# First weight slab loaded in quarters between x rows, two pooling sums moved into the first gate block, and separate cells for the last unit's partial sums

**Profile.** One profiled execution on the slowest core, in us unless ns is written; L12 is line 12 of the kernel. 1 busy time (PEld: TensorE's weight loads), 2 busy tenths in 40 slices (PEclk: granted clock), 3 DMA queues, 4 the chain that ended last, 5 costly groups with the idle time before them and its releaser, 6 DMA issues.

```text
span 900.2 us, 14507 instructions; the slowest of 8 cores (896.3 to 900.2 us)
## 1 busy us (share of the span) xinstructions
PE 875.1 (97%) x4888; PEld 447.7 (50%) x4888; DVE 438.6 (49%) x715; ACT 261.0 (29%) x515; POOL 128.3 (14%) x242
## 2 busy tenths in 40 slices
PE   4999999999999999999999999999999999999996
PEld 2544566654664566456644444444444444444443
DVE  4689565657435322433267664565651331232146
ACT  4563533223322123012226614332231011101123
POOL 4535112002100000100022001120120000000002
PEclk9999999999999999999999999999999999999999
DMA  8984842749709824943695994353774844352504
GB/s 208 219 167 78 118 75 38 127 98 157 129 24 180 171 34 84 166 92 68 110 173 171 214 203 72 59 90 44 132 114 62 135 88 68 55 113 47 94 24 164
DMA packets 57116, 100.50 MB, mean 112 GB/s; under 512 B 41538, under 2 KB 42178, under 8 KB 49748
## 3 DMA queue, kind: packets, MB, share of 16 engines
q0 software_dynamic: 10336, 66.75, 43.5%
q1 hardware_dynamic: 46564, 32.63, 15.3%
q10 hardware_dynamic: 144, 0.20, 0.1%
HBM read 139.36 MB, written 11.53 MB: 168 GB/s over the span
## 4 chain that ended last, share of the span: by engine, by line
PE 91%; DMA 4%; DVE 2%; issue 1%; ACT 1%; POOL 0%; DVEq 0%; POOLq 0%; ACTq 0%; SPq 0%
PE ps L422 87%; DMA ring<-w_f 1%; DMA ring<-w_a 1%; DVE R L319 1%; DMA R<-R 1%; PE ps L765 1%; PE ps L829 1%; DVE R L323 1%; DMA xres<-xm 0%; PE ps L407 0%; PE ps L746 0%; PE ps L766 0%; ACT R L315 0%; PE ps L540 0%; PE ps L723 0%
## 5 line engine op out<-in xcount | busy, mean ns | idle before, releaser
L422 PE MATMUL ps<-hT,ring 128*128 128x368 bf16 (+2 forms) x2720 | 506.5, 343 | 3.0 <-DVE qeZ L323 1.1
L422 PEld LDWEIGHTS ps<-hT,ring 128*128 128x128 bf16 x2720 | 260.5, 98 | 230.3 <-issue 7.9
L313 ACT ACTIVATE sgt<-ps 128x368 f32<-128x368 f32 (+2 forms) x207 | 109.6, 530 | 432.7 <-PE ps L422 381.2
L422 PE MATMUL ps<-ring,R 128*128 128x512 bf16 (+2 forms) x1028 | 222.5, 377 | 0.0
L319 DVE TENSOR_TENSOR R<-ps,sgt 128x368 bf16<-128x368 f32 (+1 forms) x110 | 66.1, 601 | 237.1 <-PE ps L422 229.7
L422 PEld LDWEIGHTS ps<-ring,R 128*128 128x128 bf16 (+1 forms) x1028 | 101.3, 99 | 118.3 <-issue 1.2
L319 DVE TENSOR_TENSOR xres<-xres,ps 128x512 f32<-128x512 f32 (+2 forms) x103 | 69.7, 680 | 66.2 <-PE ps L422 66.0
L422 PE MATMUL ps<-R,ring 128*128 128x368 bf16 (+1 forms) x320 | 70.6, 343 | 0.0
L315 ACT ACTIVATE R<-xres 128x1024 bf16<-128x1024 f32 (+3 forms) x45 | 45.8, 1018 | 83.3 <-DVE xres L323 43.4
L186 POOL DMA_DIRECT2D ring<-w_f x34 | 18.6, 549 | 294.4 <-PE ps L422 292.8
L422 PE MATMUL ps<-ring,hT 128*128 128x512 bf16 (+1 forms) x272 | 60.3, 379 | 0.0
(11 more groups left out here) (113 smaller groups left out, 443.9 us busy)
## 6 DMA issues: line engine op xcount, KB each, us to landing
ring<-w_f POOLq DMA_DIRECT2D x30, 1024.0 KB, 11.9
ring<-w_a POOLq DMA_DIRECT2D x24, 1024.0 KB, 12.3
y_p<-xres SPq DMA_DIRECT2D x15, 512.0 KB, 2.8
xres<-xp POOLq DMA_DIRECT2D x8, 512.0 KB, 12.3
R<-xp SPq DMA_DIRECT2D x8, 512.0 KB, 6.6
xres<-xp SPq DMA_DIRECT2D x8, 512.0 KB, 31.2
ring<-w_f POOLq DMA_DIRECT2D x4, 768.0 KB, 11.9
R<-sgla SPq DMA_DIRECT2D x2, 1024.0 KB, 10.6
```

What stands on the lines that cost most here:

```text
L313: T.op('act', lambda e: e.activation(out=out, in_=in_, func=func, scale=scale, bias=bias), reads=rd, writes=wr)
L422: return [(lambda e, k=k: e.matmul(out, lhsT=lw(k), rhs=rx(k), start=(k == 0), stop=(k == K - 1))) for k in range(K)]
```

**Timings so far.**

| what | value |
|---|---|
| time, median of 3 runs | 901.42 us (901.03 to 901.44) |
| the profiled execution: its own time, and its span on the slowest core | 901.29 us, 900.2 us |
| spans of the 8 cores | 896.3 to 900.2 us |
| granted TensorE clock | 0.998 to 0.999 of full speed |
| TensorE matmul busy | 875.1 us, 97% of the span |
| VectorE, ScalarE, GpSimd busy | 49%, 29%, 14% |
| chain that ended last, TensorE's share | 91% |

**Reference program.**

```python
h = rmsnorm(x, g_mix)                     # D_MODEL = 1024
u, q, k, v, og, zr, ga, gb = split(h @ w_in)
# branch A: pooling mixer, 4 channel groups of 128, trailing windows 2/4/8/16
outs[g] = window_sum(u_g, w) / count - u_g
y_a = ((pooled @ w_pool_group) * pool_scale) @ w_pool_proj
# branch B: gated linear attention, 4 heads, per-head norm, silu(og) gate
y_b = gla(q, k, v, decay(zr)) @ w_gla_proj
x = x + (sigmoid(ga) * y_a + sigmoid(gb) * y_b) @ w_out
x = x + swiglu(rmsnorm(x, g_ffn))         # D_FF = 2816
y = rmsnorm(x, g_final)
```

**Modification.** The first slab is loaded as four column quarters. The second quarter is issued right after the first, the third after x unit 2, the fourth after x unit 3; x units 3 and 4, the second slab and the constants move in the issue order. The projection of the first three units is done a quarter (two of the eight k steps) at a time across three PSUM banks, and the twelve filler matmuls become three groups of three. The scaling of the later units moves one step back, so that squares run three units ahead of the transposes. The history columns of the sample rows are written to a scratch tile by ScalarE and copied into place by GpSimd. The window sums of block B, groups 2 and 3, leave the output gate projection: a generator gives one of their operations at each step of the first gate block, with temporaries of their own, and the pooling matmuls of block B follow that gate block, those of S come ahead of it. In the final unit the partial sums stand in cells of 32 bytes each.

```diff
     def slab_topup():
...
+            if j == 0:
+                if sl['q'] < 4:
+                    q = sl['q']
+                    sl['q'] += 1
+                    T.dma('pool', f'd_rq{q}', [(dst[:, q * 1024:(q + 1) * 1024], src[:, q * 1024:(q + 1) * 1024])],
+                          writes=[dst[:, q * 1024:(q + 1) * 1024]])
+                sl['issued'] += sl['q'] == 4
+                break
...
     slab_topup()
-    for u in range(2, 4):
-        load_x(0, u, 'pool')
+    slab_topup()
+    load_x(0, 2, 'pool')
+    slab_topup()
...
-    loads = {0: [lambda: load_x(0, 4, 'pool')], 1: [lambda: load_x(0, 5, 'pool')],
-             2: [lambda: load_x(0, 6, 'pool'), lambda: load_x(0, 7, 'pool'), load_cs, more_slab],
-             4: [load_hist], 5: [more_slab], 6: [load_wpg], 7: [more_slab]}
+    loads = {0: [lambda: load_x(0, 3, 'pool'), slab_topup], 1: [lambda: load_x(0, 4, 'pool'), lambda: load_x(0, 5, 'pool')],
+             2: [lambda: load_x(0, 6, 'pool'), lambda: load_x(0, 7, 'pool'), more_slab],
+             3: [load_cs], 4: [load_hist], 5: [more_slab], 6: [load_wpg], 7: [more_slab]}
...
-        def windows(blk, g):
+        def windows_g(blk, g, wt):
...
+            tt(wt[0][:, 0:ln], E[:, 1:n], E[:, 0:ln], ALU.add)
+            yield
+            bi, sh = 0, 2
+            for lv in range(g):
+                ln -= sh
+                tt(wt[1 - bi][:, 0:ln], wt[bi][:, sh:sh + ln], wt[bi][:, 0:ln], ALU.add)
+                bi = 1 - bi
+                sh *= 2
+                yield
...
+        glate = [gfin_bc[:, 0:544], gffn_bc[:, 0:544]]
...
+            us_ = sqb[:, g * NS:(g + 1) * NS].rearrange("p (s t) -> p s t", s=16)
+            T.op('pool', lambda e: e.tensor_copy(out=E[:, :, 15:19], in_=us_), reads=[us_], writes=[E[:, :, 15:19]])
...
-                act(xe[g][:, :, 15:19], ps[:, 0:NS].rearrange("p (s t) -> p s t", s=16), AF.Copy)
+                act(sqb[:, g * NS:(g + 1) * NS], ps[:, 0:NS], AF.Copy)
...
             n1s(1)
             n1a(0)
             nb(0)
+            warm(3)
             n1s(2)
             n1a(1)
             nb(1)
+            warm(3)
             n1a(2)
             nb(2)
-            warm(12)
+            warm(3)
             n1s(3)
             n1s(4)
             n1a(3)
-            vp(0)
+            wv8 = w8(rv)
+            vb = [nbank() for _ in range(3)]
+
+            def vq(i, q):
+                c0, r, us = ucol(units[i])
+                out = banks[vb[i]][0:r, :]
+                pe([(lambda e, k=k: e.matmul(out, lhsT=hT[:, k, c0:c0 + r], rhs=wv8[:, k, :], start=(k == 0), stop=(k == 7)))
+                    for k in (2 * q, 2 * q + 1)], [rv[:, q * 1024:(q + 1) * 1024], hT[:, 2 * q:2 * q + 2, c0:c0 + r]], [banks[vb[i]][:, :]])
+            for q in range(3):
+                for i in range(3):
+                    vq(i, q)
             n1s(5)
-            n1a(4)
-            vp(1)
             nb(3)
             n1s(6)
-            n1a(5)
-            vp(2)
+            n1a(4)
+            for i in range(3):
+                c0, r, us = ucol(units[i])
+                vq(i, 3)
+                cpy(vTM[0:r, us, :], banks[vb[i]][0:r, :])
             for i in range(4, 9):
                 nb(i)
                 if i + 3 < 9:
                     n1s(i + 3)
-                if i + 2 < 9:
-                    n1a(i + 2)
+                if i + 1 < 9:
+                    n1a(i + 1)
                 vp(i - 1)
...
-            load_gf()
             j_og, rog = next_slab('a', 2)
-            og_all(rog, [lambda: windows('B', 2), lambda: windows('B', 3)])
+            og_all(rog, [])
...
-            for b_ in ['A', 'B']:
+            for b_ in (['A', 'S'] if has_s else ['A', 'B']):
...
             if has_s:
-                yield from gate('a', 0, r0, rp, cols[:1])
-                for i_, cost in enumerate(gate('a', 0, r0, rp, cols[1:2])):
-                    if i_ < 4:
-                        pool_mix('S', i_)
+                late = chain(windows_g('B', 2, glate), windows_g('B', 3, glate))
+                for cost in gate('a', 0, r0, rp, cols[:1]):
+                    next(late, None)
                     yield cost
-                yield from gate('a', 0, r0, rp, cols[2:])
+                for _ in late:
+                    pass
+                load_gf()
+                gflush()
+                for g in range(4):
+                    pool_mix('B', g)
+                    yield 0.22
+                yield from gate('a', 0, r0, rp, cols[1:])
...
-                act(junk[:, c0_:c0_ + n], xt, AF.Square, scale=1.0 / 32.0, accum=gst[:, k:k + 1])
+                act(junk[:, c0_:c0_ + n], xt, AF.Square, scale=1.0 / 32.0, accum=gst[:, 8 * k:8 * k + 1])
...
-                T.op('pool', lambda e: e.tensor_scalar(out=gst[:, 4:5], in0=gst[:, 0:1], scalar1=gst[:, 1:2], scalar2=EPS,
-                                                       op0=ALU.add, op1=ALU.add), reads=[gst[:, 0:2]], writes=[gst[:, 4:5]])
+                T.op('pool', lambda e: e.tensor_scalar(out=stat[:, 0:1], in0=gst[:, 0:1], scalar1=gst[:, 8:9], scalar2=EPS,
+                                                       op0=ALU.add, op1=ALU.add), reads=[gst[:, 0:1], gst[:, 8:9]], writes=[stat[:, 0:1]])
```

More of the change, by code:

```diff
@@ L2 @@
 from contextlib import ExitStack
+from itertools import chain
 import concourse.bass as bass
@@ L343, in build_program @@
         slabs += [('f', 0), ('f', 1), ('f', 2), ('g', 0), ('g', 1)] + [('f', j) for j in range(3, 15)]
-    sl = {'issued': 0, 'done': [False] * len(slabs), 'next': 0, 'limit': 1}
+    sl = {'issued': 0, 'done': [False] * len(slabs), 'next': 0, 'limit': 1, 'q': 0}
     def slab_topup():
@@ L620, in windows @@
             E = Eb[:, g, e0:e0 + n]
-            ws = wsums(E, n, g)
+            ln = n - 1
+            tt(wt[0][:, 0:ln], E[:, 1:n], E[:, 0:ln], ALU.add)
[7 more added lines that the diff above has]
+                yield
+            ws = wt[bi][:, 0:ln]
             o = 16 - w
@@ L628, in windows @@
                 tt(pooled[:, g, SC + NS:SC + SR], mt, E[:, 15:31], ALU.subtract)
+            yield
+        def windows(blk, g):
+            for _ in windows_g(blk, g, wtmp):
+                pass
+        glate = [gfin_bc[:, 0:544], gffn_bc[:, 0:544]]
         def swindows(g):
@@ L819, in build_program @@
         if has_s:
-            j_v, rv = next_slab('a', 0)
+            j_v, rv = 0, ring[0]
+            sl['next'] = 1
             def nb(i):
@@ L855, in build_program @@
                     n1s(i + 3)
-                if i + 2 < 9:
-                    n1a(i + 2)
+                if i + 1 < 9:
+                    n1a(i + 1)
                 vp(i - 1)
             vp(8)
+            assert sl['q'] == 4
             slab_release(j_v)
@@ L1163, in final_q @@
                 xt = xres[:, u, c0_:c0_ + n]
-                act(junk[:, c0_:c0_ + n], xt, AF.Square, scale=1.0 / 32.0, accum=gst[:, k:k + 1])
+                act(junk[:, c0_:c0_ + n], xt, AF.Square, scale=1.0 / 32.0, accum=gst[:, 8 * k:8 * k + 1])
                 tt(xg[:, c0_:c0_ + n], xt, gfin_bc[:, c0_:c0_ + n], ALU.mult)
             def final_l(u):
-                T.op('pool', lambda e: e.tensor_scalar(out=gst[:, 4:5], in0=gst[:, 0:1], scalar1=gst[:, 1:2], scalar2=EPS,
-                                                       op0=ALU.add, op1=ALU.add), reads=[gst[:, 0:2]], writes=[gst[:, 4:5]])
+                T.op('pool', lambda e: e.tensor_scalar(out=stat[:, 0:1], in0=gst[:, 0:1], scalar1=gst[:, 8:9], scalar2=EPS,
+                                                       op0=ALU.add, op1=ALU.add), reads=[gst[:, 0:1], gst[:, 8:9]], writes=[stat[:, 0:1]])
             def final_w(u):
[L1172 to L1175, removed]
+                T.op('pool', lambda e: e.tensor_scalar(out=stat[:, 8:9], in0=gst[:, 16:17], scalar1=stat[:, 0:1], scalar2=None, op0=ALU.add),
+                     reads=[gst[:, 16:17], stat[:, 0:1]], writes=[stat[:, 8:9]])
+                r_ = stat[:, 16:17]
+                tt(r_, stat[:, 8:9], negh[:, 0:1], ALU.pow, eng='pool')
                 t0 = p * PT + u * 128
```

**Forecast.** TensorE, busy for 97% of the span, was taken to bound the kernel. Start 2.9, tail 0.6 and middle 1.1, less 0.5 backlog, gave 4.1 us, so 897.3 us; likeliest range 894.8 to 900.6 us.

**After the run.** Change in run time: +0.39%.

With the change the kernel takes 904.76 us against 901.29 us before: a ratio of 1.0039, 95% interval 1.0025 to 1.0053, so 3.5 us slower where 4.1 us faster were forecast.

A forecast was written before the change was run, and what follows sets the result against it.

The forecast's parts named there:

- the backlog of the moved sums: First gate block: nine moved operations, about 7.7 us, delay the pooling matmuls behind it; a loss of 0.5 us.
- the losing case: Quarters land no earlier than the whole slab; TensorE waits on 4.7 us left by the moved sums: about 904.4 us.
- The output gate projection: Middle: with two pooling sums moved out, the 1.08 us TensorE loses just behind this projection returns, about 1.1 us.
- The start: Value projection: matmuls begin near 17.5 us as quarters land, so three units end earlier; a gain of 2.9 us.
- The last unit's cells: Tail: separate cells remove ScalarE's 0.71 us wait for GpSimd at the last square; about 0.6 us returned.

The follow-up runs named there:

- the start alone: Kernel before with only the first slab in quarters, fillers in three groups, later squares and scratch tile for history columns: 901.80 us, ratio 1.0005.

**Why the prediction was wrong.**

The main cause of the slower kernel is the two window sums in the first gate block. Their nine VectorE operations cost 5.9 us there: with them left out, and zeros pooled in their place, the changed kernel took 898.73 us, 2.4 us less than before, with them 904.76 us. TensorE waits 3.1 us for them ahead of the last two pooling matmuls of block B, and because it stands idle there its granted clock falls to 0.50 behind the wait on seven of the eight cores. With ten matmuls without use in the longer of the two waits, and three behind the shorter, the clock stayed whole and the kernel took 902.92 us, so the clock is at least 1.8 us of the 5.9. The rest, at most about 1 us, isn't divided further. Undoing the move alone gives back less: with the sums in their old place the changed kernel took 902.38 us, so of the 3.5 us lost 2.0 went and 1.5 stayed (by the ratios, 1.0039 and 1.0017), with another wait in place of this one.

Point by point:

- The prediction gave the backlog of the moved sums 0.5 us. This is the step that failed: the mechanism was named, on the right matmuls, but the sum took it at less than a tenth of its price. Its own numbers gave the price: nine operations of some 0.8 us into a block of 8 us in which VectorE was 63% busy leave 4.7 us over. That number stood in the losing case, coupled there to a start that gives nothing, and came to 904.4 us; measured were 904.76. That the two lie so close is in part luck. The operations were cheaper than taken (0.69 us each, 6.2 in all, which leaves 3.2 us over by the same sum, beside 3.1 us of wait measured), and the clock, which no term held, and the gain of 0.6 us at the end, which did not come, made up for it.
- The output gate projection was to give back 1.1 us. It did: the first attention step started 1.5 us earlier, of which 0.3 came from the start, and the wait for VectorE there is gone.
- The start was to give 2.9 us and gave 0.3. Its first half held: the matmuls did begin 3.5 us earlier (16.91 for 20.40 us, median), the clock rose earlier too (at 15.5 to 18.6 us on the eight cores, for 18.1 to 20.7), and the first three units, for which the 2.9 us were worked out, were projected 2.7 us earlier (23.47 for 26.19 us, median). What failed is the step from there to the end of the stage, which took that gain as kept. TensorE had no wait within the value projection before, and now waits 2.1 us in it (median). x unit 4 lands 1.1 us later than before (22.95 for 21.84 us), and its square stands in ScalarE's queue ahead of the copy of x unit 2's transposes, for which the next projection matmul waits 0.3 to 2.0 us on the eight cores. The later units wait for VectorE, whose scaling waits for GpSimd, which stands still beside VectorE (1.22 us for an operation of 0.22). That this queue and this chain spend the head start is read from the trace and not shown by a run: the start alone made no difference (ratio 1.0005, 0.9995 to 1.0015), but there the wait at the query and key projection grew from 1.1 to 2.4 us, and putting the scaling back in its earlier place moved the end of the stage by only 0.26 us, to a later time. One reading was off, too: the prediction had the projection of the kernel before begin just before x unit 2 arrives, while ScalarE squares that unit from 19.19 us and the projection begins at 20.95.
- The last unit's cells were to give 0.6 us and gave nothing: from the last matmul to the end it takes 7.55 us, 7.31 before. ScalarE no longer waits for GpSimd, but GpSimd's next sum took 0.99 us in place of 0.42, as it ends only behind a VectorE operation of 1.28 us on the unit before. The path to the end went through that operation already. The Trainium skill, SBUF — State Buffer, section "Who interferes with whom", states that a VectorE instruction with two SBUF inputs contends with a GpSimd instruction that reads SBUF, over a port pair under an exclusive lock; the 0.99 us agree with that.

With the sums back in their old place (902.38 us) TensorE lost 2.4 us at the query and key projection in place of 1.1, and the clock fell behind it on five cores. With the fillers of the start in one PSUM bank, as many as before, the wait was 1.6 us and the clock stayed whole in that place, so the two extra banks caused the longer wait; the time did not fall (903.51 us). On four cores the clock fell behind another wait there, but that is not shown as the reason: with the scaling moved back as well it fell behind that wait on one core, and the kernel took 903.25 us. Why these two kernels stay slow, and why their times stand 0.9 us further above their spans than the others, is open, as is the 0.5 us that the changed kernel loses in the second pass.

**What to carry to other kernels.**

Before work is moved to an engine that "has time", add it to what the engine does in that very block, and look for the next instruction elsewhere that waits for its result: in an in-order queue the backlog arrives there whole. Where the waiting engine is TensorE at full clock, allow for the lower clock behind the wait in the price. A stage that starts earlier ends earlier only if its inputs and the chain behind each input do too; look above all for an operation that waits for a late input and stands ahead of a needed one in the same queue.

**What was not expected of the hardware.**

- A wait of 2.3 us on TensorE, the longer of two within 5 us, was followed by a granted clock of 0.50: on the slowest core from 106 to 112 us, about half as long on six others, on core 4 not at all, with the same wait. The same program so has cores with and without the stretch, and the slowest core sets the time. The Trainium skill, TensorE: Matmul & The Clock Gate, section "HAM oscillation — how this bites in real kernels", describes waits for DMA, longer than this one, after which the next matmuls run at the lower clock; the clock of 0.50 and the eight matmuls in 2.66 us for 1.41 agree.
- Ten matmuls without use in a wait of 2.3 us kept the granted clock at 1.00 and made the kernel 1.8 us faster, though they ran 0.3 us beyond the wait.
- Two banks more for fillers, some 65 us earlier, made a wait 2.4 us long in place of 1.6, on all eight cores, and for a later VectorE result.
